# Last expert turn of both MoE layers: the gate and up products stand ahead of turn 6's rows, and the two halves of the down product are issued together

## The edit

Only the first round is changed, and there only turn 7 (q == NQ - 1), in each layer:

- TensorE issues gate_up(7) first. Of out_rows(6), the samples and j = 1 follow behind it, then act_turn(7), then j = 2, 3 and 4. These go to banks 7, 0 and 1 instead of 7, 5 and 6 (out_bank), and so no longer wait for VectorE.
- VectorE does the product of turn 7 (activated gate times up) ahead of rows_out(6), no longer behind it.
- TensorE issues down_half(0) and down_half(1) one behind the other, then rows_half(0) and rows_half(1).
- ScalarE copies both halves of down's result; VectorE has no copy in this turn, and does rows_half(0) and rows_half(1) in a row.

```diff
--- before.py
+++ after.py
@@ -430,6 +430,10 @@
         def row_bank(k):
 
             return 5 + k % 3
+
+        def out_bank(q, j, first):
+
+            return (5, 6, 7, 0, 1)[j] if first and q == NQ - 2 else row_bank(j)
 
         block = ctx.enter_context(nc.Block())
 
@@ -1377,20 +1381,23 @@
                             mm(ps[:, row_bank(1 + i), :], pwT[:, q % 2, P * i:P * (i + 1)], ysb[:, 512 * hf:512 * (hf + 1)],
                                start=True, stop=True).then_inc(s.o_ps, 1)
 
-                    def out_rows(q):
-                        W(s.y_ev, 2 * NQ, 2 * q + 2)
-                        W(s.pw_rdy, NQ, q + 1)
-                        if q:
-                            W(s.xadd, 5 * NQ, 5 * q)
-                        for qr in range(4):
-                            last = mm(ps[TS * qr:TS * (qr + 1), row_bank(0), 0:QC], pwT[:, q % 2, TP:T],
-                                      ysb[:, QC * qr:QC * (qr + 1)], start=True, stop=True)
-                        last.then_inc(s.o_ps, 1)
-                        for j in range(1, 5):
+                    def out_rows(q, js=range(5)):
+                        if 0 in js:
+                            W(s.y_ev, 2 * NQ, 2 * q + 2)
+                            W(s.pw_rdy, NQ, q + 1)
+                            if q:
+                                W(s.xadd, 5 * NQ, 5 * q)
+                            for qr in range(4):
+                                last = mm(ps[TS * qr:TS * (qr + 1), row_bank(0), 0:QC], pwT[:, q % 2, TP:T],
+                                          ysb[:, QC * qr:QC * (qr + 1)], start=True, stop=True)
+                            last.then_inc(s.o_ps, 1)
+                        for j in js:
+                            if j == 0:
+                                continue
                             i, hf = (j - 1) // 2, (j - 1) % 2
-                            if j >= 3:
+                            if j >= 3 and out_bank(q, j, first) == row_bank(j):
                                 W(s.xadd, 5 * NQ, 5 * q + j - 2)
-                            mm(ps[:, row_bank(j), :], pwT[:, q % 2, P * i:P * (i + 1)], ysb[:, 512 * hf:512 * (hf + 1)],
+                            mm(ps[:, out_bank(q, j, first), :], pwT[:, q % 2, P * i:P * (i + 1)], ysb[:, 512 * hf:512 * (hf + 1)],
                                start=True, stop=True).then_inc(s.o_ps, 1)
 
                     def rows_taken(q):
@@ -1439,7 +1446,7 @@
 
                     def turn(q):
                         if q:
-                            if q == NQ - 1:
+                            if q == NQ - 1 and not first:
                                 out_rows(q - 1)
                             gate_up(q, range(KD))
                             if first and q == X_TURN:
@@ -1451,7 +1458,11 @@
                                 pe.wait_ge(s.hot_dve, 3 * layer + 3)
                             if q < NQ - 1:
                                 out_rows(q - 1)
+                            elif first:
+                                out_rows(q - 1, (0, 1))
                             act_turn(q)
+                            if first and q == NQ - 1:
+                                out_rows(q - 1, (2, 3, 4))
                             if q + 1 < NQ:
                                 gather(q + 1, range(KD))
                         else:
@@ -1460,8 +1471,8 @@
                             gather(1, range(3, KD))
                         if first and q == NQ - 1:
                             down_half(0)
+                            down_half(1)
                             rows_half(0)
-                            down_half(1)
                             rows_half(1)
                         else:
                             down(q)
@@ -1898,6 +1909,9 @@
                         else:
                             W(s.dn_ps, NQ, q + 1)
                         A_(ysb[:, 0:512], ps[:, 3, :], ACT.Copy).then_inc(s.y_ev, 1)
+                        if first and q == NQ - 1:
+                            W(s.dn_ps, NQ, q + 1)
+                            A_(ysb[:, 512:1024], ps[:, 4, :], ACT.Copy).then_inc(s.y_ev, 1)
                         if first and q == 0:
                             for a in (0, 2):
                                 act.wait_ge(s.spb_ps, 4 * layer + a + 1)
@@ -2485,7 +2499,7 @@
                             i, hf = (j - 1) // 2, (j - 1) % 2
                             xs = x[:, i, 512 * hf:512 * (hf + 1)]
                             W(s.o_ps, 5 * NQ, 5 * q + j + 1)
-                            V.tensor_tensor(xs, xs, ps[:, row_bank(j), :], ALU.add).then_inc(s.xadd, 1)
+                            V.tensor_tensor(xs, xs, ps[:, out_bank(q, j, first), :], ALU.add).then_inc(s.xadd, 1)
 
                     def rows_half(hf):
                         q = NQ - 1
@@ -2539,12 +2553,12 @@
                             swap()
                         if q:
                             places_back(q)
-                        if q == NQ - 1:
+                        if q == NQ - 1 and not first:
                             rows_out(q - 1)
                         W(s.silu, NQ, q + 1)
                         V.tensor_tensor(av[:, q % 2], ps[:, q % 2, DE:2 * DE], sg[:, q % 2], ALU.mult)\
                             .then_inc(s.act, 1)
-                        if 0 < q < NQ - 1:
+                        if 0 < q < NQ - 1 or first and q == NQ - 1:
                             rows_out(q - 1)
                         if first and q == X_TURN:
                             dve.wait_ge(s.hot_act, 3 * layer + 2)
@@ -2557,10 +2571,10 @@
                             rows_in(q + 1)
                         if first and q == NQ - 1:
                             rows_half(0)
-                        W(s.dn_ps, NQ, q + 1)
-                        V.tensor_copy(ysb[:, 512:1024], ps[:, 4, :]).then_inc(s.y_ev, 1)
-                        if first and q == NQ - 1:
                             rows_half(1)
+                        else:
+                            W(s.dn_ps, NQ, q + 1)
+                            V.tensor_copy(ysb[:, 512:1024], ps[:, 4, :]).then_inc(s.y_ev, 1)
                         if q == 0:
                             if first:
                                 for a in (1, 3):
```

## The computation

```python
def hier_moe(h, w_rg, w_re, w_gate, w_up, w_down):     # 4 groups x 8 experts, top 2 of one group
    ...
    gates = jnp.sum(jax.nn.one_hot(expert_idx, N_EXPERTS, dtype=jnp.float32) * weights[..., None], axis=-2)
    hg = jnp.einsum('nld,edf->nlef', h, w_gate)        # 1024 -> 256 for each of 32 experts
    hu = jnp.einsum('nld,edf->nlef', h, w_up)
    act = jax.nn.silu(hg) * hu * gates.astype(h.dtype)[..., None]
    return jnp.einsum('nlef,efd->nld', act, w_down)    # 256 -> 1024, summed over the experts
```

## Baseline

| | us |
|---|---|
| median of 3 executions | 1093.09 |
| the three | 1088.87, 1093.09, 1093.34 |
| profiled execution | 1091.27 |
| its span (first to last instruction or transfer) | 1089.6 |
| TensorE busy in the span | 971.3 (89%) |
| VectorE, ScalarE, GpSimd busy | 430.4, 237.3, 89.0 |
| mean granted TensorE clock | 0.962 |

### Its profile

The page is one execution under the profiler, slowest core; times in us unless marked ns, Lnnn a source line. Parts: engine busy times, 40 slices in busy tenths (PEclk is TensorE's granted clock), DMA queues, the critical chain, the costliest instruction groups (busy, mean ns, idle before and its releaser), DMA issues.

```text
span 1089.6 us, 17694 instructions
## 1 busy us (share of the span) xinstructions
PE 971.3 (89%) x6606; PEld 573.9 (53%) x6606; DVE 430.4 (39%) x1116; ACT 237.3 (22%) x504; POOL 89.0 (8%) x199
## 2 busy tenths in 40 slices
PE   8999988899889999887888899999999998777685
PEld 6777766575886365443444344444454655334341
DVE  3724444454865345333333400252002463224343
ACT  3321135452401042111110221241001411010112
POOL 6333241040000000000000000000000000000000
PEclk9999998999999999999998999999999999899899
DMA  9851175794801497999999974423434799999994
GB/s 286 244 177 24 51 263 193 252 319 179 305 1 49 155 394 311 421 420 421 420 421 419 359 256 155 155 107 128 162 116 174 328 400 420 421 421 421 418 414 160
DMA packets 90060, 292.58 MB, mean 269 GB/s; under 512 B 16099, under 2 KB 52507, under 8 KB 62030
## 3 DMA queue, kind: packets, MB, share of 16 engines
q1 hardware_dynamic: 75508, 267.63, 64.0%
q0 software_dynamic: 5152, 17.05, 4.8%
q10 hardware_dynamic: 9306, 6.67, 2.0%
HBM read 286.17 MB, written 5.16 MB: 267 GB/s over the span
## 4 chain that ended last, share of the span: by engine, by line
PE 69%; DMA 20%; DVE 5%; ACT 2%; issue 2%; SPq 1%; ACTq 0%; DVEq 0%
DMA arena<-in_moe_w_up 20%; PE ps L1309 12%; PE ps L1529 10%; PE ps L865 10%; PE ps L1619 4%; PE ps L977 3%; PE ps L1295 2%; PE ps L789 2%; PE ps L990 2%; PE ps L1066 2%; PE ps L780 1%; PE ps L809 1%; PE ps L1522 1%; PE ps L1145 1%; PE ps L1135 1%
## 5 line engine op out<-in xcount | busy, mean ns | idle before, releaser
L1309 PE MATMUL ps<-arena,hT 128*32 128x512 f32 x1024 | 133.4, 672 | 52.1 <-DMA arena<-in_moe_w_up 52.1
L1529 PE MATMUL ps<-arena,hT 128*128 128x512 f32 x256 | 112.4, 599 | 0.0
L865 PE MATMUL ps<-hT,arena 128*128 128x288 f32 x448 | 110.0, 407 | 0.0
L1309 PEld LDWEIGHTS ps<-arena,hT 128*32 128x32 f32 x1024 | 37.4, 122 | 133.8 <-issue 132.3
L1295 PE MATMUL ps<-lvl,htok 128*128 128x128 f32 (+1 forms) x768 | 95.5, 281 | 7.8 <-DVE x L2488 7.7
L1295 PEld LDWEIGHTS ps<-lvl,htok 128*128 128x128 f32 x768 | 90.2, 191 | 20.9 <-issue 11.4
L865 PEld LDWEIGHTS ps<-hT,arena 128*128 128x128 f32 x448 | 84.6, 190 | 23.5 <-issue 0.5
L1529 PEld LDWEIGHTS ps<-arena,hT 128*128 128x128 f32 x256 | 48.9, 192 | 60.6 <-issue 60.2
L1393 PE MATMUL ps<-arena 128*128 128x512 f32 x112 | 55.3, 618 | 4.4 <-DVE x L2482 4.4
L1341 PE MATMUL ps<-arena 128*32 128x512 f32 x448 | 51.0, 595 | 0.0
L2474 DVE TENSOR_SCALAR hT<-ps,nw 128x128 f32<-128x128 f32 (+1 forms) x64 | 22.5, 354 | 70.3 <-PE ps L1295 70.3
(11 more groups left out here) (473 smaller groups left out, 1259.0 us busy)
## 6 DMA issues: line engine op xcount, KB each, us to landing
arena<-in_moe_w_gate SPq DMA_DIRECT2D x64, 1024.0 KB, 20.2
arena<-in_moe_w_up SPq DMA_DIRECT2D x64, 1024.0 KB, 21.7
arena<-in_moe_w_down SPq DMA_DIRECT2D x56, 1024.0 KB, 21.7
arena<-in_cache_k SPq DMA_DIRECT2D x64, 256.0 KB, 3.9
arena<-in_cache_v POOLq DMA_DIRECT2D x64, 256.0 KB, 3.8
arena<-in_w_in_odd SPq DMA_DIRECT2D x16, 1024.0 KB, 10.7
arena<-in_w_in_even SPq DMA_DIRECT2D x14, 1024.0 KB, 9.4
arena<-in_moe_w_down SPq DMA_DIRECT2D x16, 512.0 KB, 15.2
```

Source lines behind the costliest of these rows:

```text
L865: last = mm(ps[:, c % 4, 0:T], w[:, k, P * (c % 2):P * (c % 2 + 1)], hT[:, k, :], start=k == 0, stop=k == KD - 1)
L1309: last = mm(ps[EC * j:EC * (j + 1), q % 2, :], xgT[q % 2][:, k, EC * j:EC * (j + 1)], ring[:, sl:sl + 2, DE * k:DE * (k + 1)], start=k == ...
L1529: last = mm(ps[:, bank, :], hT[:, k, P * i:P * (i + 1)], ring[:, oslot(2 * n):oslot(2 * n) + 2, QC * k:QC * (k + 1)], start=k == 0, stop=k ...
```

## Forecast, written ahead of the run

The prediction took streaming expert weights to bound the MoE parts, with gate_up(7) waiting for its last transfer. Two layers of +1.0 us for rows and +2.0 us for the clock gave +6.0 us, forecast 1098.2, range 1093.0 to 1101.

## Measured

The edit hardly moved the run time (+0.48%).

The changed kernel took 1096.11 us in the median of 10 executions (1094.52 to 1100.95), the kernel before 1092.08 in 10 of its own (1087.85 to 1093.43). The ratio is 1.0048, with a 95% interval of 1.0032 to 1.0065: 5.2 us slower, between 3.5 and 7.1. The ratio weighs all executions (the means are 1096.6 and 1091.5); the two medians are 4.0 us apart. The forecast was +6.0 us and 1098.2, within 1093.0 to 1101. The time alone doesn't decide between the forecast and its rival (a), in which the clock doesn't fall (1094.2 to 1096.2): only the traces do.

A forecast was written before the change was run, and what follows sets the result against it.

The forecast's parts named there:

- rival (a): Ahead of gate_up(7): the clock doesn't fall in both layers or in one, +2.0 to +4.0 us, 1094.2 to 1096.2; chance 0.13.
- The transfer sets gate_up(7): Start of gate_up(7), both layers: set by its last up unit's landing, so moving it ahead gains 0.0, bound about 0.3 us.
- Rival (b): Layer 0: gate_up(7) starts ahead of 605.75 because its last up unit lands earlier; 1090.8 at full size; chance 0.10.
- Rows behind gate_up: Turn 6's rows, now behind gate_up(7), no longer hidden by the transfer: down starts 2.2 us late in a layer.
- The block: Both halves of down in turn 7 together: 6.70 us instead of 7.84 to the last rows, 1.1 us gained.
- The two together: Moved rows and joined halves of down in the last turn: +1.0 us for a layer, bounds -0.2 and +2.9.
- The clock: Empty wait ahead of gate_up(7): TensorE's clock falls, so gate_up(7) takes +2.0 us for a layer, bounds +1.36 and +2.84.
- The slow start by the skill: The skill's page says not to fit TensorE's slow start; dropping the clock term would make the sum +2.0 us.
- Late right halves (c): Down of turn 7: right halves of its weights land over 4 us late; one us beyond that gives 1099.2; chance 0.03.
- Does it come through?: Behind each layer's last turn: later loads follow TensorE's own progress, so both delays count whole, +6.0 us in sum.
- The range: Whole kernel: 1093.0 to 1101; the forecast's own bounds were given as +3.6 to +9.0 us.

The follow-up runs named there:

- the move alone: Changed kernel with the old order of down's halves, gate_up(7) still ahead of turn 6's rows, against the kernel before: ratio 1.0059, repeated 1.0075.
- The filled version: Changed kernel with idle matmuls (10 in layer 0, 14 in layer 1) in the wait ahead of gate_up(7), against the kernel before: ratio 0.9991, repeated 0.9995.

## Review

### Why the prediction was right, step by step

- **The transfer sets gate_up(7).** Right. The last up unit of layer 1 was issued at 1048.85 and landed 19.52 us later, at 1068.37; gate_up(7) started at 1068.71, 0.34 behind it. In layer 0: 590.98 and 19.13, 610.11; start 610.46, 0.35 behind. Rival (b), a gain from an earlier start, is out by the first column of the table.
- **Rows behind gate_up, +2.2.** From the end of gate_up(7) to the start of down 1082.00 - 1077.77 = 4.23 us, before 1071.29 - 1069.16 = 2.13: +2.10. One sentence of the working doesn't add up, though the sum does: 4.2 us of rows less gaps of 1.6 would be 2.6. From TensorE's free moment to the start of down it was 2.31 us, of which the transposes took 0.3, so the room was 2.0 and not the 1.6 of the recorded waits.
- **The block, -1.1.** 6.83 against 7.84: -1.01. The wait that takes the place of the copies is the one named, VectorE's first addition (L2515), 0.86 us long.
- **The two together, +1.0 for a layer.** 11.06 against 9.97: +1.09 in both layers, and 11.07 and 11.05 us in the second trace of the changed kernel.
- **The clock, +2.0 for a layer, bounds 1.36 and 2.84.** In the changed kernel +2.42, +1.99, +2.87 and +1.63. With the four of the move alone (2.77, 2.74, 2.96, 1.68) the mean is 2.38. The size was a little low. In layer 0 the four are 2.42 to 2.96, so the upper bound, from ten turns of one trace, was too narrow by 0.1. Rival (a), that the clock stays, didn't happen in any of eight. The prediction put its waits of 5.8 and 7.5 us in the middle of those that cost the clock; 7.5 is near the longest shown, 7.60. It did no harm, since the cost doesn't grow with the wait here: 5.73 us ahead of the gate_up of 10.03, 8.04 ahead of that of 8.70.
- **The slow start by the skill.** The advice of the Trainium skill's page "TensorE: Matmul & The Clock Gate", section "What's actually happening", not to fit the slow start would have given +2.0 us in all. The filled version, whose clock stays up, has +2.2 us in the last turns of its trace; the changed kernel has 6.7. The page's "<1% of a typical kernel span" agrees with this trace, where the term is 4.4 of 1099.4 us, 0.4%; but for an edit of this size it is most of the effect.
- **Late right halves (c).** Not late. The last one was issued at 1068.3 in layer 1 and the shortest landing was 9.3 us, so it was there by about 1078, and down starts at 1082.00. TensorE shows no wait in the block; 3.64 us for 32 passes, as down of turn 6.
- **Does it come through?** Yes in the last turns. The comparison gives +5.2 and not the 6.7 of the trace. What was not foreseen is that TensorE's clock also falls or stays, by the execution, in unchanged places, such as the 1.5 us in the middle. That +6.0 lies so near to +5.2 is partly luck: the clock term was too low by 0.5 us in all, and the 1.5 us go the other way.
- **The range.** Its "+9.0" has no working: the bounds given for the terms yield +7.7, if only the clock goes to its upper one. The upper end of 1101 was worked out from the +7.7 and the median.

### What to carry to other kernels

Before moving a product ahead of other work, compare its start with the landing of its last transfer, not with the idle time shown ahead of it: in layer 0 no idle time was shown, and the product was bound by its transfer all the same. Work that stands in a transfer's wait is free twice, since it also keeps TensorE's clock up; taken out, it cost 1.1 us of new order, what the block gave back already counted, and 2.2 us of clock for each layer. In this kernel a lower clock cost time only where nothing downstream waited for a transfer, so look for it at the end of a streamed part, and in the parts without one, first.

### What the runs showed of the hardware that was not expected

Executions differ in part by how long TensorE stays at the lower clock between 160 and 190 us, in code that no kernel here changes. The stretch from 160 to 190 us in the first trace of the kernel before, in the second one, and in the changed kernel:

```profile
160.00:190.00 30.00, 25.04 (x222) 20.45 (x221) 13.21 (x26) 14.91 (x28) 5.28 (x10) 0.83 0.59 189
...
160.00:190.00 30.00, 25.05 (x262) 20.43 (x261) 14.33 (x27) 16.43 (x29) 5.29 (x10) 0.94 0.70 216
...
160.00:190.00 30.00, 25.04 (x169) 19.79 (x169) 10.57 (x24) 12.36 (x26) 4.92 (x10) 0.72 0.50 158
```

The mean clock is 0.83, 0.94 and 0.72, and in the same 25 us of busy time 222, 262 and 169 matmul passes are recorded. gate_up(1) of layer 0 starts at 428.1, 426.2 and 432.8 us. Over all 14 traces it started at 425.2 to 426.4 where this stretch had 0.94, at 426.6 to 428.2 with 0.77 or 0.83, and at 429.4 to 432.8 with 0.72. Of the 9.7 us between the two first profiled executions, 4.8 were thus lost before any line of the change ran. It isn't the whole spread: of the move alone the trace that reached gate_up(1) 1.4 us earlier ended 1.0 us later.
